# Loads of 1 MB as 256 rows of 4 KB in place of 128 rows of 8 KB, in a hybrid decoder layer on 8 cores

### What does this kernel compute?

```python
h = rms_norm(x, norm_mix_pre)
q, k, v, u, gate_a, gate_s = split(h @ w_in)          # w_in: 2048 x 9728
attn = dilated_window_attention of 12 heads in 3 groups, mixed by softmax of the log-sum-exp
attn_branch = attn @ w_attn_up                        # 512 x 2048
y = gelu(s5_ssm(u, ...))
ssm_branch = (y @ w_glu_v) * sigmoid(y @ w_glu_g)     # 1024 x 2048 each
merged = sigmoid(gate_a) * attn_branch + sigmoid(gate_s) * ssm_branch
x = x + rms_norm(merged @ w_out, norm_mix_post)       # 2048 x 2048
h = rms_norm(x, norm_ffn_pre)
f = (silu(h @ w_ffn_gate) * (h @ w_ffn_up)) @ w_ffn_down   # 2048 x 5632 twice, 5632 x 2048
return x + rms_norm(f, norm_ffn_post)
```

### What does the change do?

A piece of 128 x 2048 floats is stored in DRAM as two halves, each 128 rows of 1024 floats: the first half holds columns 0 to 1023 of every partition, the second the others. The host writes the arrays in this order. A load reads both halves in one DMA, so its source is 256 rows of 4 KB, and every partition receives two of them, side by side as before. The weight stream, the pieces for u and the token-major input are stored so; x_t stays as it was. Loads of single tiles (512 columns) read rows of 2 KB as before, now from a half.

```diff
+        def halves(ap):
+            return ap.rearrange("h p n -> p h n")
...
                 if kind == "p" and STREAM[i][0] == "token":
-                    return A["x_tok"][STREAM[i][1]]
-                return A["wh" if kind == "h" else "w"][i]
+                    return halves(A["x_tok"][STREAM[i][1]])
+                return halves(A["wh" if kind == "h" else "w"][i])
+
+            def source_tile(load, k):
+                kind, i = load
+                if kind == "x":
+                    return source(load)[:, tile_cols(k)]
+                return A["wh" if kind == "h" else "w"][i][k // 2, :, 512 * (k % 2):512 * (k % 2) + 512]
 
             def load_tile(load, k):
-                sp.dma_start(raw[slot_of(load)][:, tile_cols(k)], source(load)[:, tile_cols(k)]
+                sp.dma_start(raw[slot_of(load)][:, tile_cols(k)], source_tile(load, k)
                              ).then_inc(tile_in[load][k], 16)
...
                     slot = slot_of(load)
-                    sp.dma_start(raw[slot][:, :], source(load)).then_inc(raw_in[slot], 16)
+                    dst = raw[slot][:, :] if load[0] == "x" else raw[slot][:, :].rearrange("p (h n) -> p h n", h=2)
+                    sp.dma_start(dst, source(load)).then_inc(raw_in[slot], 16)
...
                 slot = slot_of(("h", h))
-                act.dma_start(raw[slot][:, :], A["wh"][h]).then_inc(raw_in[slot], 16)
+                act.dma_start(raw[slot][:, :].rearrange("p (h n) -> p h n", h=2), halves(A["wh"][h])
+                              ).then_inc(raw_in[slot], 16)
...
-    return np.stack(order), np.stack(heavy)
+    return half_rows(np.stack(order)), half_rows(np.stack(heavy))
+
+
+def half_rows(a):
+    return np.ascontiguousarray(a.reshape(a.shape[0], P, 2, 1024).transpose(0, 2, 1, 3))
```

More of the change, by code:

```diff
@@ L1622 @@
         by_block = local.reshape(4, 16, 8, 4, 512)[:, :, list(CLASSES)].transpose(3, 2, 1, 0, 4)
-        in_maps.append({**shared, "x_tok": np.ascontiguousarray(by_block).reshape(4, P, 2048), "x_t": np.ascontiguousarray(by_class.reshape(P, KT * SEQ)),
+        in_maps.append({**shared, "x_tok": half_rows(np.ascontiguousarray(by_block).reshape(4, P, 2048)), "x_t": np.ascontiguousarray(by_class.reshape(P, KT * SEQ)),
                         "x_own": np.ascontiguousarray(by_class[:, :, 7, :]), "dist": distances(core)})
```

### Where does the old version spend its time?

How to read it: one execution, slowest core, us unless ns; L and a number is a source line. 1 busy time by engine, 2 the same in 40 slices (tenths; PEclk the granted TensorE clock), 3 DMA queues, 4 the chain that set the end, 5 groups by cost and what they waited for, 6 DMA issues and landing times.

```text
span 871.1 us, 10670 instructions; the slowest of 8 cores (861.8 to 871.1 us)
## 1 busy us (share of the span) xinstructions
PE 721.3 (83%) x3769; PEld 364.8 (42%) x3769; DVE 191.3 (22%) x522; ACT 127.1 (15%) x214; POOL 89.7 (10%) x104
## 2 busy tenths in 40 slices
PE   5999988998989999999996987677767676667674
PEld 4555444654559647844443432222222222222121
DVE  3452300164764477200114000000000000000001
ACT  5531101211111113211101200000000000000001
POOL 0038403623200020000002000000000000000001
PEclk9888887899998999989997999999999999999998
DMA  7967898689789999999999999999999999999992
GB/s 216 327 237 237 265 208 329 245 289 332 267 322 280 338 340 346 327 341 338 343 338 343 342 343 329 343 344 342 333 339 344 342 333 337 343 347 334 333 341 111
DMA packets 49522, 271.93 MB, mean 312 GB/s; under 512 B 14016, under 2 KB 14528, under 8 KB 17600
## 3 DMA queue, kind: packets, MB, share of 16 engines
q1 hardware_dynamic: 47312, 262.35, 90.2%
q10 hardware_dynamic: 2160, 8.91, 3.0%
HBM read 268.62 MB, written 2.62 MB: 311 GB/s over the span
## 4 chain that ended last, share of the span: by engine, by line
PE 39%; SPq 28%; DMA 23%; DVE 4%; issue 2%; ACT 2%; ACTq 0%; DVEq 0%
SPq L548 25%; PE ps L650 18%; DMA raw<-w 18%; PE ps L603 4%; PE ps L726 3%; DMA raw<-wh 3%; PE ps L641 2%; PE ps L590 2%; PE ps L684 2%; SPq L529 2%; DMA raw<-x_t 2%; DMA u_d<-u_st 1%; PE ps L668 1%; PE ps L646 1%; PE ps L755 1%
## 5 line engine op out<-in xcount | busy, mean ns | idle before, releaser
L650 PE MATMUL ps<-raw,h_st 128*64 128x512 f32 x704 | 168.9, 605 | 68.6 <-DMA raw<-w 62.7
L650 PEld LDWEIGHTS ps<-raw,h_st 128*64 128x64 f32 x704 | 49.9, 137 | 169.7 <-issue 168.5
L650 PE MATMUL ps<-raw,f_st 128*64 128x512 f32 x352 | 85.0, 601 | 41.6 <-DMA raw<-w 41.5
L650 PE MATMUL ps<-raw,h_dil 128*64 128x512 f32 x416 | 112.0, 674 | 8.4 <-DMA raw<-w 8.4
L726 PEld LDWEIGHTS ps<-fold,ev 128*128 128x128 f32 x440 | 54.9, 194 | 43.4 <-issue 42.9
L650 PEld LDWEIGHTS ps<-raw,f_st 128*64 128x64 f32 x352 | 25.1, 136 | 96.1 <-issue 95.9
L726 PE MATMUL ps<-fold,ev 128*128 128x64 f32 x440 | 61.7, 283 | 4.1 <-ACT ev L903 4.1
L1180 DVE TENSOR_TENSOR f_st<-ps,act_t 128x256 f32<-128x256 f32 x11 | 4.7, 425 | 243.5 <-PE ps L726 243.5
L650 PEld LDWEIGHTS ps<-raw,h_dil 128*64 128x64 f32 x416 | 30.1, 150 | 66.0 <-issue 65.4
L603 PE MATMUL ps<-a_both,heavy_high 128*128 128x512 f32 x128 | 43.7, 425 | 0.0
L903 ACT ACTIVATE ev<-ps,rstd 128x512 f32<-128x512 f32 x22 | 15.1, 687 | 188.7 <-PE ps L650 187.3
(11 more groups left out here) (205 smaller groups left out, 716.1 us busy)
## 6 DMA issues: line engine op xcount, KB each, us to landing
raw<-w SPq DMA_DIRECT2D x235, 1024.0 KB, 32.2
raw<-wh ACTq DMA_DIRECT2D x6, 1024.0 KB, 9.5
raw<-x_tok SPq DMA_DIRECT2D x4, 1024.0 KB, 13.8
raw<-x_t SPq DMA_DIRECT2D x3, 1024.0 KB, 13.4
u_d<-u_st ACTq DMA_DIRECT2D x8, 256.0 KB, 6.3
raw<-wh SPq DMA_DIRECT2D x4, 256.0 KB, 7.8
raw<-x_t SPq DMA_DIRECT2D x4, 256.0 KB, 7.3
raw<-wh SPq DMA_DIRECT2D x1, 1024.0 KB, 10.9
```

The costliest lines, as they stand in the source:

```text
L650: mm = nc.tensor.matmul(o[rows, :], own(4 * j + k), w[:, k, :], start=first and k < 2, stop=last and k >= 2)
```

### What were the times without the change?

| what | value |
|---|---|
| time, median of 3 runs | 871.08 us (868.66 to 871.19) |
| the profiled execution's own time | 872.61 us |
| its span, slowest core (core 7) | 871.1 us |
| spans of the eight cores | 861.8 to 871.1 us |
| TensorE (PE) busy | 721.3 us, 83% of the span |
| VectorE, ScalarE, GpSimd busy | 22%, 15%, 10% |
| bytes moved on the core | 271.93 MB, mean 312 GB/s |
| mean granted TensorE clock by die | 0.948 and 0.942 |

### Faster or slower?

The edit cost 2.3% of the run time.

The change made the kernel slower: 1.0227 times the time before, 95% interval 1.0194 to 1.0259. The medians are 894.15 us (885.61 to 895.41, five runs) against 868.83 us (866.95 to 871.19, five runs); the ratio leaves out runs in which one die was disturbed, the medians hold them. Measured again later the ratio was 1.0229 (1.0166 to 1.0293). The profiled execution took 885.61 us, 13.0 us more than the profiled one of before, and its span is 884.1 us against 871.1 us, again 13.0 us more.

The account below looks back on a forecast made before the run. The prediction took the weight loads to bound the kernel from about 300 to 855 us. A 1.2% higher rate saves 6.5 us and the first 300 us about 1 us, giving 863 us, 8 times in 10 between 848 and 878.

Parts of the forecast that it names:

- The stage: From about 300 to 855 us, 555 us, the kernel goes at the pace of the weight loads; 1% of rate is 5.5 us.
- 1 us of gain from that stretch: In the first 300 us, not bound by the rate alone, the change was to give about 1 us.
- fewer loads in flight: Issue queue: twice the descriptors leave half as many loads, of about ten; half still covers one load many times over.
- the sign of the rate: Load-bound stage: smaller packets alternate better between places in memory, raising the mean from 339 to near 343 GB/s, 6.5 us less.
- the price of a packet: Load-bound stage: a price per packet should be small, as the last load, in 2 KB rows, arrived at 325 and 337 GB/s.
- the way to the other side: Load-bound stage: 4 KB packets cost half of what 2 KB rows suggest, 1.2%, giving 878 us; slower by over 0.3% had chance 0.27.

### Why was the prediction wrong?

The forecast was 863 us, a little faster, with a range of 848 to 878 us; the kernel took 894.15 us as the median, 885.61 us in the profiled execution, and 1.0227 times the time before.

**Main cause.** A packet has a price of its own, about 10 ns for each DMA engine, and the stage that decides the end is bound by the loads, so it is paid in full. Cutting the 1 MB loads into 256 packets of 4 KB instead of 128 of 8 KB lowered the rate from 340 to 330 GB/s in the second half of the kernel. Shown by four kernels: 4 KB packets read from the old addresses ran at 330 GB/s too and took 1.0134 times the time before; 8 KB packets read from two places 512 KB apart kept 337 GB/s and 1.0025 times; 4 KB packets with one DMA for each half, so that none alternates, ran at 328.6; 2 KB packets, from four places 256 KB apart, ran at 315 GB/s and took 923.26 us.

**What held.** The stage: the prediction said that from about 300 us on the time goes at the pace of the loads and that 1% of rate is 5.5 us. The rate fell by 2.7%, which on the 187.5 MB left at 300 us is 15.5 us. In the two profiled executions the last load landed only 12.15 us later, as the changed kernel had moved 1.0 MB more by 300 us, 3.1 us of it. The prediction had 1 us of gain from that stretch, but this is no gain of smaller packets: TensorE's mean granted clock there was 0.87 to 0.89 before and 0.95 to 0.98 after. At like clocks (0.87 to 0.89, the same four cores in another trace of the change) the change moved 278.5 in place of 281.0 GB/s, which costs 2.3 us. With the 15.5 us that makes an estimate of about 18 us, and the timed runs are 17 to 22.5 us apart.

That fewer loads in flight would cost nothing also held, though it was not half of them: a load landed after 22.5 us in place of 32.2, about 7.1 in place of 10.4 at a time, and the DMA share stayed at 1.00. With one DMA for each half only 5.3 loads of 1 MB were in flight, as few as with 2 KB packets (5.2), and the rate was 328.6 GB/s in place of their 315.

**The step that failed: the sign of the rate.** "Smaller packets alternate better between places in memory", so that the mean would rise from 339 to near 343 GB/s. Nothing in the trace showed a lack of alternation. The single stretches of 345 and 347 GB/s that this rested on were windows of 6 and 12 us, two to four loads long, and such windows scatter about any mean: the changed kernel, at 330.5 on average, has slices (22 us each) of 316 and 342 GB/s beside each other. Here the peak of a short window was no rate that the stage could be brought to.

**The term that was mis-sized: the price of a packet.** The prediction called it small, because the last load of the kernel before, in 2 KB rows, arrived at 325 and 337 GB/s, and it took half of that gap for 4 KB, 1.2%, as the way to the other side, 878 us. These were windows of 4 us at the end of the stream. The packets of the first, from 846 to 850 us:

```profile
DMA packets 193, 1.30 MB, mean 325 GB/s; under 512 B 21, under 2 KB 21, under 8 KB 39
```

Only 18 of the 193 are rows of 2 KB (39 less 21), and 154 are rows of 8 KB; so the 325 GB/s were not the rate of 2 KB rows. In the second window the DMA share was 0.84. A whole stage of 2 KB packets runs at 315 GB/s, 7.3% below 8 KB, and one of 4 KB packets 2.7% below. With 2.7% in place of 1.2% the same sum would have given 871 + 15, that is 886 us. That the profiled execution took 885.61 us is in part luck: it is the shortest of five, and the median is 894.15 us.

The Trainium skill bears on this in DMA: Bandwidth & Descriptors, section "Why small descriptors are slow (HBM only)": the DMA engine's internal bus loses about 3 cycles for each packet, beside one cycle for every 32 bytes. An estimate by that page, with each row as a packet, gives a 1 MB load 2 x (128 + 3) / (256 + 3), or 1.012 times the time when it is cut into 4 KB. The traces agree in the direction and not in the size: 3.173 over 3.086 us is 1.028.

**What is not settled.** Source and destination were cut together, so it isn't known whether the time of a packet is spent in the DMA engine, on the read from DRAM or on the write into SBUF. The 10 ns at 2 KB rest on one execution that also read four places; 2 KB packets from the old addresses were not run. The change as a whole stood about 1% above 4 KB packets from the old addresses both times (1.0227 and 1.0134; 1.0229 and 1.0115 on one chip, where the intervals overlap). On that chip every run of the change had a pair of cores or more at a mean granted clock of 0.928 to 0.95, and the runs behind the 1.0115 had no core below 0.959. At like clocks both stood at 1.020 of the kernel before, one of them against a single run of it. The traces leave 0.3 to 0.4% that the two halves may cost at 4 KB (331.75 and 333.0 GB/s; 874.5 and 872.0 us for the cores at 0.965 or more).

### What carries over to other kernels?

Where a stage's DMA share is 1.00, count packets as well as bytes: in this kernel each DMA engine paid about 10 ns a packet, so rows of 8 KB ran at 340 GB/s, of 4 KB at 330 and of 2 KB at 315. Lay DRAM out so that a partition's share of a load is one row, as long as the tile allows. Before pricing such a change from a trace, look for a stretch of many loads in the new size; if there is none, a window of a few microseconds at the end of a stream doesn't replace it.

### What did the runs show of the hardware?

- The rate still grows from 2 KB to 8 KB packets, by 7.9% (315 to 339.75 GB/s), with all eight cores loading. The Trainium skill, DMA: Bandwidth & Descriptors, section "Specifications", puts the smallest transfer for the full rate at 512 B. Here the measurement decides: 2 KB packets were not at the full rate.
- The queue holds no fixed number of descriptors or of loads: by the median time to landing 10.4 loads of 128 packets were in flight, 7.1 of 256 and 5.2 of 512, which is 83, 113 and 167 packets for each DMA engine. With a DMA for each half, of 128 packets of 4 KB, it was 10.7 DMAs.
- With two places 512 KB apart in place of one stretch the rate was 0.8% lower with 8 KB packets (337 for 339.75 GB/s), and with 4 KB packets it was the same in one pair of traces (330.5 and 330.25) and 0.4% lower in another (331.75 and 333.0). Two traces of one and the same kernel also differed by 0.4% (330.5 and 331.75).
